# Value pages of paged decode attention: issued by SyncE in one line with the key pages instead of by GpSimd

**Profiler page.** How to read it: one execution, slowest core, us unless ns; L and a number is a source line. 1 busy time by engine, 2 the same in 40 slices (tenths; PEclk the granted TensorE clock), 3 DMA queues, 4 the chain that set the end, 5 groups by cost and what they waited for, 6 DMA issues and landing times. The chain is left out here.

```text
span 3338.7 us, 54821 instructions
## 1 busy us (share of the span) xinstructions
PE 2918.4 (87%) x17753; PEld 1487.0 (45%) x17753; DVE 1372.5 (41%) x2711; ACT 972.1 (29%) x2213; POOL 442.0 (13%) x780
## 2 busy tenths in 40 slices
PE   5999999996889999999997899828999999999940
PEld 1444444444556666666665354423333333333310
DVE  2333332325657777878875445360000000000019
ACT  1122222224555656666663011100111111111114
POOL 0000000002333222222221000000000000000015
PEclk7999999998999999999998999859999999999975
DMA  8222211118888888776764644219999576665659
GB/s 288 102 93 93 74 40 38 41 38 284 314 312 317 297 271 287 249 254 225 239 206 151 183 173 151 75 33 332 325 325 359 205 251 228 236 213 182 220 194 344
DMA packets 278809, 687.82 MB, mean 206 GB/s; under 512 B 29134, under 2 KB 30414, under 8 KB 278470
## 3 DMA queue, kind: packets, MB, share of 16 engines
q1 hardware_dynamic: 208414, 455.13, 40.4%
q0 software_dynamic: 64656, 219.07, 18.5%
q10 hardware_dynamic: 5528, 11.02, 0.9%
HBM read 604.22 MB, written 80.90 MB: 205 GB/s over the span
## 5 line engine op out<-in xcount | busy, mean ns | idle before, releaser
L468 PE MATMUL z<-w_in_sb,hT 128*128 128x512 f32 (+1 forms) x1360 | 598.8, 595 | 20.5 <-ACT hT L514 20.5
L468 PEld LDWEIGHTS z<-w_in_sb,hT 128*128 128x128 f32 (+1 forms) x1360 | 249.9, 187 | 334.5 <-issue 319.9
L932 POOL DMA_DIRECT2D v_ring<-cache_v x512 | 276.3, 540 | 770.0 <-issue 765.1
L1009 PE MATMUL ps_turned<-ident,k_ring 128*128 128x128 f32 x2048 | 305.1, 288 | 13.5 <-DVE kTs L1206 13.5
L1965 PE MATMUL e_gu<-wg,xT 128*64 128x512 f32 x1312 | 294.8, 602 | 16.7 <-DMA wg<-w_exp_gate 16.6
L1993 PE MATMUL e_y<-wd,ehT 128*64 128x512 f32 x1312 | 294.1, 601 | 15.1 <-DMA wd<-w_exp_down 15.1
L1009 PEld LDWEIGHTS ps_turned<-ident,k_ring 128*128 128x128 f32 x2048 | 230.7, 145 | 170.7 <-issue 143.8
L1107 ACT ACTIVATE kTs<-ps_turned 128x512 f32<-128x512 f32 x384 | 224.5, 598 | 243.5 <-PE ps_turned L1009 239.9
L1965 PE MATMUL e_gu<-wu,xT 128*64 128x512 f32 x1312 | 288.7, 592 | 4.9 <-DMA wu<-w_exp_up 4.9
L2036 DVE TENSOR_TENSOR hh<-e_gu,sg 128x512 f32<-128x512 f32 x41 | 28.4, 692 | 578.4 <-PE e_gu L1965 578.4
L1133 ACT ACTIVATE p_probs<-p_scores,neg_chunk_max 128x512 f32<-128x512 f32 (+3 forms) x320 | 196.6, 624 | 46.9 <-DVE neg_chunk_max L1250 46.8
(11 more groups left out here) (318 smaller groups left out, 3331.7 us busy)
## 6 DMA issues: line engine op xcount, KB each, us to landing
v_ring<-cache_v POOLq DMA_DIRECT2D x512, 256.0 KB, 4.4
k_ring<-cache_k SPq DMA_DIRECT2D x512, 256.0 KB, 4.3
wg<-w_exp_gate SPq DMA_DIRECT2D x33, 2048.0 KB, 9.5
wu<-w_exp_up SPq DMA_DIRECT2D x33, 2048.0 KB, 11.5
wd<-w_exp_down SPq DMA_DIRECT2D x33, 2048.0 KB, 9.5
scratch_y<-y SPq DMA_DIRECT2D x41, 512.0 KB, 9.1
V<-w_ada SPq DMA_DIRECT2D x10, 2048.0 KB, 8.0
w_in_sb<-w_in SPq DMA_DIRECT2D x5, 2048.0 KB, 17.5
```

What stands on the lines that cost most here:

```text
L468: last = pe.matmul(z[0:R, c, :], hT[:, k, 0:R], w[:, k, c * 512:(c + 1) * 512], start=(k == 0), stop=(k == KD - 1))
L932: eng.dma_start(ring[:, u, j, :], cache[0, ds(page, 1)].rearrange(layout)).then_inc(arrived[u], 16)
L1009: last = pe.transpose(turned("turn_k", n, h)[:, j * P:(j + 1) * P], k_ring[:, n % K_RING, j, h * P:(h + 1) * P], ident[:])
```

**Old kernel.**

| | before |
|---|---|
| median of 3 runs | 3334.61 us |
| lowest and highest | 3330.73 and 3336.39 us |
| span of the profiled execution | 3338.7 us |
| mean granted TensorE clock | 0.938 |
| TensorE matmul busy | 2918.4 us (87%) |
| VectorE busy | 1372.5 us (41%) |
| ScalarE busy | 972.1 us (29%) |
| GpSimd busy | 442.0 us (13%) |
| first and last value page issued | 763.3 and 1798.7 us |

**Task.**

```python
k_past = cache_k[l][page_table].reshape(n_dec, -1, N_HEADS_A, 2, DK)   # 4 heads, 2 maps, 64
v_past = cache_v[l][page_table].reshape(n_dec, -1, N_HEADS_A, DV)      # 4 heads, 128
...
s_past = jnp.einsum('bqhmd,bkhmd->bhmqk', q, k_past) * scale
p = jax.nn.softmax(jnp.concatenate([s_past, s_new], axis=-1), axis=-1)
a = p[:, :, 0] - lam * p[:, :, 1]
return (jnp.einsum('bhqk,bkhe->bqhe', a[..., :n_past], v_past)
        + jnp.einsum('bhqk,bkhe->bqhe', a[..., n_past:], v_new))
```

**Patch.** SyncE takes over the loads of the value pages. Those of the first two steps are issued between the first key pages; each later one stands in the common list right behind the product with the values that frees its place in the ring. The block of GpSimd is gone. The pages, the buffers and what each load waits for are as they were.

```diff
@@ attention_order
             put(t + values, "times_v", n - 1)
+            if n - 1 + V_RING < steps:
+                put(t + values + 0.01, "load_v", n - 1 + V_RING)
             put(t + values + o_keep, "keep_o", n - 1)
@@ attention, block.sync
                     pages(sp, io["cache_k"], "o p h m d -> p (o h m d)", k_ring, n, n % K_RING, k_in)
 
+                def load_v(n):
+                    if n >= V_RING:
+                        sp.wait_ge(pv_done, n - V_RING + 1)
+                    pages(sp, io["cache_v"], "o p h e -> p (o h e)", v_ring, n, n % V_RING, v_in)
+
...
                     load_k(n)
                     if n < 2:
                         load_q(n)
+                        load_v(n)
                 for what, *where in order:
                     if what == "load_k":
                         load_k(*where)
+                    elif what == "load_v":
+                        load_v(*where)
...
-            @block.gpsimd
-            def _(pool):
-                pool.wait_ge(table_in, 16)
-
-                def load_v(n, u, round_):
-                    waited(pool, pv_done, n - V_RING + 1)
-                    pages(pool, io["cache_v"], "o p h e -> p (o h e)", v_ring, n, u, v_in)
-                for n in range(ALL):
-                    load_v(n, n % V_RING, n // V_RING)
```

**Effect.** The edit cost 5.1% of the run time.

| | before | after |
|---|---|---|
| median | 3335.5 us | 3504.64 us |
| lowest and highest of 4 runs | 3330.73 to 3336.39 us | 3502.73 to 3510.26 us |
| span of the profiled execution | 3338.7 us | 3508.5 us |

The ratio is 1.0514, with a 95% interval from 1.05 to 1.0528: the kernel is slower by 169 us. The prediction said 3475 us, between 3425 and 3530.

What follows compares the result with a forecast made beforehand. The prediction took TensorE with its neighbours, at first also the transfers, as the attention stage's pacer, and SyncE's issue as the new bound early on. Losses of 100, 30 and some 10 us sum to 140: 3475 us, between 3425 and 3530.

Steps and rivals of the forecast that it cites:

- the first two stretches: Attention stage, 56 steps of 7.14 us, then 37 of 8.11 us: SyncE's issue, about 8.9 us a step, becomes the bound.
- the prediction's strongest way to no change: SyncE's 1.10 us is mostly idle gaps closing under backlog, under 0.9 us a page: 3330 us; chance of the same 0.04.
- The sum: Losses of 100, 30 and some 10 us in the attention stage, together 140 us, giving 3475 us.
- first 56 steps: Start of the attention stage: each step grows from 7.1 to 8.9 us, 100 us lost.
- next 37 steps: Middle of the attention stage: each step grows from 8.1 to 8.9 us, 30 us lost.
- the rest: End of the attention stage: uneven steps and slower issues on a nearly full SyncE cost some 10 us.
- the upper end of its range: Whole kernel: TensorE's granted clock of 0.93 falls further, or issues take 1.25 us, for 3530 us.
- the prediction's three steps: Attention stage before the change: four value pages take 7.14, 8.11 and 9.68 us in its successive parts.
- The third stretch: Last 31 steps of the attention stage: SyncE stays below 9.7 us, busy nine tenths; some 10 us lost.
- TensorE's clock: TensorE's granted clock of 0.93 could fall further with more idle time, an upward risk towards 3530 us.

**Why the prediction was right.**

**The main cause.** The prediction said that SyncE, at 1.10 us for each of eight pages, would need longer for a step than TensorE and become the bound in the first two stretches. That is what happened. The kernel became 169 us slower because SyncE now issues eight pages in each step of the attention stage, and each page takes 1.10 us of its own sequence: a read of the page number from the table, the arithmetic on it, and the issue. In the trace after, eight steps of its line take 72.8 us, 9.10 us each; the product with the values comes every 9.11 us in the first 56 steps, where it came every 6.89 us. With each page number a constant of the program instead of a value read from the table, and SyncE still issuing all eight pages in the same order behind the same waits, the kernel took 3310.9 us instead of 3504.6; the pages fetched were other ones.

**The bound before the change.** The prediction took TensorE, its neighbours and partly the transfers as the pacer, at 7.1 us a step. The true step of the first 56 is 6.89 us. With the table reads gone and both streams still on SyncE it fell to 6.41 us at 339 GB/s, so TensorE was not at its limit in these steps; the issue lines or the transfers' timing held it a little. Of the 27 us gained there, 12 us are idle time of TensorE before the product with the values (11.9 us before, 0.2 us without the reads). What caused the rest was not taken apart.

**SyncE's price for a page.** The prediction read 1.10 us a page from four key pages in a row, and this held under a full line. The chance that the gaps in it would close under a backlog, the prediction's strongest way to no change, did not come true: the gaps hold the table read and the arithmetic on the page number, which the timeline of issues does not draw (269 and 152 ns a page are their two longest instructions). With constant page numbers four pages take 1.75 us instead of 3.63, and reads added to SyncE's key line cost 0.57 us each. The Trainium skill, page "DMA: Bandwidth & Descriptors", section "Issuing engines are not separate DMA queues", says that issuing from several engines only saves the sequencer's time to start a transfer. The runs agree: one queue moved 339 GB/s, more than the 315 GB/s of two queues before. The same section calls that time usually small relative to the transfer. Here it is not: at 339 GB/s 256 KB take 0.77 us (an estimate from the two numbers), less than the 1.10 us that SyncE needs to start them.

**The sum.** It came to 140 us and the trace shows 167 us in the stage. The terms:

| term | predicted | measured |
|---|---|---|
| first 56 steps | 100 us | 510.0 - 385.8 = 124 us |
| next 37 steps (measured: 40) | 30 us | 368.0 - 330.75 = 37 us |
| the rest | 10 us | 296.4 - 298.45 = -2 us |
| later first product with the values | none | 797.6 - 789.5 = 8 us |

The first term, the loss of the first 56 steps, was mis-sized, in both of the step lengths that it is the difference of. The step before was taken as 7.14 us, by counting value pages issued from the stage's start, where 27 us pass before the first product; cut at the products it is 6.89 us. The step after was taken as 8.9 us and is 9.11 us: eight pages are 8.8 us, the queries and stores add 0.12 us (32 issues at about 0.47 us over 128 steps), and the rest is single pages that take 0.3 to 0.5 us longer, such as four pages in a row that took 4.14 us where others took 3.64. The prediction had seen such a group, 4.08 us long, and used it for the upper end of its range only. That end does not follow from its own words: with every page at 1.25 us a step would be 10.1 us, 3.0, 2.0 and 0.4 us more than the prediction's three steps, which is about 255 us, or 3590 us, and not 3530. It was never met, as a page in the full line took 72.8/64 = 1.14 us, queries and stores included. Of the late start, about 3 us were there when the stage began (first key page at 766.4 us after, 763.6 before), which no run explains. The rest fits the order of issues, in which the second step's keys now stand behind the first step's values; no run tested it.

**The third stretch.** Some 10 us were foreseen from SyncE being busy nine tenths of the time. Nothing was lost there: a step takes 9.3 us before and after, and SyncE, whose eight pages take 9.1 us, waited 25 of its 28 us in these last 32 steps. The rings of three and two steps must then have evened out its slower pages; that is a reading, not a test.

**TensorE's clock.** The prediction feared that a clock falling with more idle time would add to the loss. In the first 56 steps the granted clock did fall, from 0.95 to 0.87, and matmuls of the same shape took longer (the mean of the key transposes of the whole kernel went from 288 to 301 ns). It went with the length of the step: 0.97 at 6.41 us, 0.90 at 8.05 and 8.20 us, 0.87 at 9.11 us. But it is not what sets the step: SyncE waited only 2.4 us in these 510 us, so a faster TensorE would have had no pages to work on.

**What was ruled out.** A slow queue: pages landed in 3.0 us after the change, 4.3 to 4.4 us before, and one queue moved 339 GB/s without the reads. With the queues as before and idle table reads added beside the keys, the kernel took 3423.2 us in one run, 84 us more than before. The shared order and its waits: the kernel without the reads has the same order and the same waits and took 3310.9 us. A loss that grows with each page moved: with two of the four value pages on SyncE the kernel took 3357.4 us, with three 3416.6, with four 3504.6, from 3338.8 with none (3335.5 in the set of runs that holds the 3504.6); the first two pages cost 19 us and the last one some 88. These three kernels alone would also fit a queue limited to 235 GB/s; the runs with the reads taken out and with reads added do not.

**What to carry to other kernels.**

An engine that only issues transfers has a budget too: multiply its distance between two issues in a row, read from the timeline with everything between them, by the issues of a step, and compare it with the step. Well below the step the line cost nothing here; beyond it each issue cost about its full length in every step (0.90 and 1.06 us for a page of 1.10). Leave a margin: six pages and the rest came to 6.7 us against a step of 6.89, and 19 us were lost already. An issue whose address is read from memory cost two and a half times as much as one with a constant address here, so look at the address before you look at the bytes. Before merging two lines, count steps from one use of the data to the next, not from the first transfer.

**What the runs showed of the hardware.**

- A page issue on SyncE took 1.10 us with a table read and 0.44 us without ((1.75 - 0.43)/3). The instructions that the trace records for the read are 269, 152 and 18 ns long, and two more of 42 and 29 ns stand before the issue; the whole read costs 0.57 us (added reads) to 0.66 us (the difference of the two issues).

```profile
L933 SPq TENSOR_LOAD <-pages x1024: 262/269/934, 765.5 to 1964.8; - x171
L933 SPq FUSED_REGOPS  x1024: 152/152/177, 766.0 to 1965.1; - x171
L933 SPq SEQ_ASSERT  x1024: 18/18/33, 766.2 to 1965.3; - x171
L934 SPq FUSED_REGOPS  x1024: 42/42/48, 766.3 to 1965.3; - x171
L934 SPq MOVE k_ring<-cache_k x512: 29/29/29, 766.4 to 1936.8; - x171
```

- One hardware queue carried 339 GB/s in 128-row pages of 256 KB, with the DMA engines 96% busy, where SyncE's hardware queue and GpSimd's software queue together had carried 315 GB/s at 90% (both over the first 56 steps).
- Both streams on SyncE with constant addresses (3310.9 us) were faster than the kernel before by 0.8%, although SyncE then issues eight pages a step. No run separates what of it is the reads that fell away and what is GpSimd's own distance of 1.15 us a page (its issues in the trace before start at 765.62 and 766.77 us).
